# Gathering an expert's tokens with the row parts stationary and the pick moving, in every step of a mixture-of-experts loop

**Trace summary.** One profiled execution on the slowest core, in us unless ns is written; L12 is line 12 of the kernel. 1 busy time (PEld: TensorE's weight loads), 2 busy tenths in 40 slices (PEclk: granted clock), 3 DMA queues, 4 the chain that ended last, 5 costly groups with the idle time before them and its releaser, 6 DMA issues.

```text
span 1073.2 us, 14429 instructions
## 1 busy us (share of the span) xinstructions
PE 1047.9 (98%) x5874; PEld 493.4 (46%) x5874; DVE 271.8 (25%) x755; ACT 166.0 (15%) x298; POOL 17.4 (2%) x26
## 2 busy tenths in 40 slices
PE   9999999999999999999999999999999999999997
PEld 7873544444444444444444444434444333334466
DVE  6673611111111111111111111111111111111143
ACT  3631411111111110011111011111111011001134
POOL 1100200000000000000000000000000000000001
PEclk9999999999999999999999999999999999999999
DMA  9976899999999999999999999999999999999931
GB/s 328 379 289 245 316 423 431 428 431 429 429 431 431 426 428 431 431 433 432 431 429 429 429 429 427 431 429 430 431 432 434 431 431 431 431 423 428 423 142 41
DMA packets 28667, 426.97 MB, mean 398 GB/s; under 512 B 4480, under 2 KB 5504, under 8 KB 10200
## 3 DMA queue, kind: packets, MB, share of 16 engines
q1 hardware_dynamic: 28632, 426.45, 94.2%
HBM read 424.61 MB, written 1.43 MB: 397 GB/s over the span
## 4 chain that ended last, share of the span: by engine, by line
PE 81%; DMA 18%; DVE 1%; ACT 0%; issue 0%; SPq 0%; ACTq 0%
PE bank L1592 31%; PE bank L1628 18%; DMA ring<-in_w 17%; PE bank L1499 5%; PE bank L1259 4%; PE bank L1480 3%; PE bank L1703 3%; PE bank L1340 3%; PE bank L1526 2%; PE bank L1608 2%; PE bank L1491 2%; PE bank L1272 1%; PE bank L1615 1%; PE bank L1570 1%; PE bank L1426 1%; PE bank L1483 1%
## 5 line engine op out<-in xcount | busy, mean ns | idle before, releaser
L1592 PE MATMUL bank<-ring,xgT 128*64 128x512 f32 x2040 | 445.7, 593 | 13.5 <-DMA ring<-in_w 13.3
L1592 PEld LDWEIGHTS bank<-ring,xgT 128*64 128x64 f32 x2040 | 146.1, 137 | 294.3 <-issue 266.0
L1628 PE MATMUL bank<-ring,actT 128*64 128x512 f32 x1024 | 233.6, 599 | 0.4 <-ACT actT L692 0.4
L1140 DVE TENSOR_SCALAR wpick<-slot_no,pos,share 128x128 f32<-128x128 f32 (+1 forms) x96 | 27.1, 339 | 378.6 <-PE bank L1592 378.6
L1628 PEld LDWEIGHTS bank<-ring,actT 128*64 128x64 f32 x1024 | 68.0, 136 | 115.0 <-issue 110.6
L690 ACT ACTIVATE sig<-gmin 128x512 f32<-128x512 f32 x32 | 20.1, 630 | 438.6 <-DVE gmin L1146 438.6
L1078 DVE TENSOR_TENSOR xgT<-bank,vecT 128x512 f32<-128x512 f32 x32 | 22.1, 691 | 208.8 <-PE bank L1491 208.0
L1499 PE MATMUL bank<-wpickT,y 64*128 64x256 f32 x528 | 66.2, 390 | 0.5 <-ACT y L706 0.5
L1499 PEld LDWEIGHTS bank<-wpickT,y 64*128 64x128 f32 x528 | 48.3, 187 | 31.6 <-issue 26.0
L703 ACT ACTIVATE y<-bank 128x512 f32<-128x512 f32 x31 | 18.5, 597 | 227.3 <-PE bank L1628 227.3
L1146 DVE TENSOR_SCALAR gmin<-bank 128x512 f32<-128x512 f32 x32 | 22.1, 692 | 106.3 <-PE bank L1592 106.3
(11 more groups left out here) (289 smaller groups left out, 614.3 us busy)
## 6 DMA issues: line engine op xcount, KB each, us to landing
ring<-in_w SPq DMA_DIRECT2D x53, 4096.0 KB, 33.9
ring<-in_w SPq DMA_DIRECT2D x85, 2048.0 KB, 31.1
w_in<-in_w_in SPq DMA_DIRECT2D x3, 2048.0 KB, 13.3
w_out<-in_w_out SPq DMA_DIRECT2D x1, 4096.0 KB, 23.9
w_pg<-in_w_pg SPq DMA_DIRECT2D x4, 1024.0 KB, 23.6
w_in<-in_w_in SPq DMA_DIRECT2D x3, 512.0 KB, 6.9
h<-in_x_prompt SPq DMA_DIRECT2D x1, 1024.0 KB, 8.7
w_pp<-in_w_pp SPq DMA_DIRECT2D x1, 1024.0 KB, 9.1
```

The costliest lines, as they stand in the source:

```text
L1140: ins = dve.tensor_scalar(wpick[0:rows, t, :], slot_no[0:rows, :], pos[0:rows, t, bass.ds(i, 1)], share[0:rows, t, bass.ds(i, 1)], ALU.is_ ...
L1592: ins = pe.matmul(bank[part][r, :], xgT[:, (k % FOUR) * W1_QUADS + k // FOUR, :], w[:, c:c + HALF], start=False, stop=(k == W1_SLOTS - 1), ...
L1628: ins = pe.matmul(bank[2][CAP * m:CAP * (m + 1), :], actT[:, half:half + CAP], pair[:, c:c + HALF], start=(f == 0), stop=(f == FF // P - 1 ...
```

**Old kernel.**

| | before |
|---|---|
| median of 3 runs | 1075.96 us (1074.65 to 1076.16) |
| span of the profiled execution | 1073.2 us |
| TensorE matmul (PE) busy | 1047.9 us (98%) |
| weight load (PEld) busy | 493.4 us (46%) |
| VectorE (DVE) / ScalarE (ACT) busy | 271.8 us (25%) / 166.0 us (15%) |
| chain of waits, by engine | PE 81%, DMA 18%, DVE 1% |
| HBM read | 424.61 MB |

**Task.**

```python
def moe(x, w_r, b_r, w1, b1, w2, b2):          # x is rmsnorm(h), 264 x 1024
    logits = xt.astype(F32) @ w_r.astype(F32) + b_r.astype(F32)
    top_v, top_i = lax.top_k(logits, TOP_K)     # 4 of 32
    gw = jax.nn.softmax(top_v, axis=-1)
    combine = jnp.sum(jax.nn.one_hot(top_i, N_EXPERTS, dtype=F32) * gw[..., None], axis=1).astype(x.dtype)
    out = jnp.zeros_like(xt)
    for e in range(N_EXPERTS):
        hdn = xt @ w1[e] + b1[e]                # 1024 x 2048
        gate = jnp.minimum(hdn[:, :D_FF_EXPERT], SWIGLU_LIMIT)
        up = jnp.clip(hdn[:, D_FF_EXPERT:], -SWIGLU_LIMIT, SWIGLU_LIMIT)
        act = (up + 1.0) * gate * jax.nn.sigmoid(SWIGLU_ALPHA * gate)
        out = out + combine[:, e:e + 1] * (act @ w2[e] + b2[e])     # 1024 x 1024
    return out.reshape(B, T, D)
```

**Change tried.** Every step gathers as step 0 did: for each of eight 64-column blocks of bank 3, the row parts (128 x 128, every fourth feature) are the stationary operand and the pick (64 columns, bf16) moves. The result is feature-major, so the row gather, ScalarE's copy to `sig` and the four transposes in W2 go, with their semaphores.

```diff
--- before.py
+++ after.py
@@ -72,7 +72,6 @@
     EMBED_BLOCK = 3
     WARM_UP = 7
     IDLE_BANKS, EARLY_SLOT = ((4, 5), (7, 6)), 4
-    TURN_AT = 2
     PARTS = 3
 
     with ExitStack() as ctx:
@@ -183,7 +182,6 @@
         ahead = h[:, 0:2, :].rearrange("p t d -> p (t d)")
         xs_quads = xs_parts[:].rearrange("p (j r q) -> p j r q", r=P, q=FOUR)
         act_rows = gmin[:].rearrange("p (r q) -> p r q", q=4)
-        xg_rows = sig[:].rearrange("p (r q) -> p r q", q=FOUR)
         wr = past_wr[:, 0:KD * NE].rearrange("p (k e) -> p k e", k=KD)
 
 
@@ -278,8 +276,6 @@
         pick_ready = sem("pick_ready")
         wpick_ready = sem("wpick_ready")
         gathered = sem("gathered")
-        rows_copied = sem("rows_copied")
-        gathered_turned = sem("gathered_turned")
         xgT_ready = sem("xgT_ready")
         b1_pick_ready = sem("b1_pick_ready")
         gate_made = sem("gate_made")
@@ -690,10 +686,6 @@
                 act.activation(sig[:], gmin[:], ACT.Sigmoid, scale=ALPHA).then_inc(sig_ready, 1)
                 act.wait_ge(act_turned, i + 1)
                 act.activation(actT[:], bank[1][:], ACT.Copy).then_inc(actT_ready, 1)
-                if not last:
-                    act.wait_ge(act_ready, i + 1)
-                    act.wait_ge(gathered, i + 2)
-                    act.activation(sig[:], bank[3][:], ACT.Copy).then_inc(rows_copied, 1)
                 act.wait_ge(wpick_turned, i + 2)
                 act.wait_ge(spread, i * 2 + 2)
                 act.wait_ge(h_added, i + NT + 2)
@@ -1072,9 +1064,9 @@
                                   expert_pick[0:PARTS * NE, bass.ds(step, 1)], None, ALU.mult
                                   ).then_inc(b1_pick_ready, 1)
 
-            def make_xgT(step, made):
-
-                dve.wait_ge(made, step if made is gathered_turned else step + 1)
+            def make_xgT(step):
+
+                dve.wait_ge(gathered, step + 1)
                 dve.tensor_tensor(xgT[:], bank[3][:].rearrange("p (k s) -> p k s", k=KD),
                                   g_ffn_wide, ALU.mult).then_inc(xgT_ready, 1)
 
@@ -1093,7 +1085,7 @@
             for m in range(2):
                 ins = dve.tensor_copy(wpick[:, :, CAP * m:CAP * m + NE], cw)
             ins.then_inc(wpick_ready, 1)
-            make_xgT(0, gathered)
+            make_xgT(0)
 
             link(dve.tensor_reduce(rounds[:, 0:1], bank[2][:, 3 * NE:4 * NE], AX.X, ALU.max))
             for r in range(1, MAX_ROUNDS):
@@ -1133,7 +1125,6 @@
             def step(i, last):
 
                 if not last:
-                    dve.wait_ge(gathered, i + 1)
                     make_pick(i + 1)
                 dve.wait_ge(slots_free, i * SLOTS + EARLY_SLOT + 1)
                 for t, rows in TILES:
@@ -1156,7 +1147,7 @@
                 dve.tensor_tensor(gmin[:], uclip[:], sig[:], ALU.mult).then_inc(act_ready, 1)
                 add_samples(i * 2 + 2, i + NT + 1)
                 if not last:
-                    make_xgT(i + 1, gathered_turned)
+                    make_xgT(i + 1)
                 if not last:
                     make_b1_pick(i + 1)
 
@@ -1458,9 +1449,9 @@
             residual_in(IDLE_BANKS[1])
 
 
-            def gather_first():
-
-                pe.wait_ge(pick_ready, 1)
+            def gather(step):
+
+                pe.wait_ge(pick_ready, step + 1)
                 for c in range(KD):
                     dst = bank[3][:, c * CAP:(c + 1) * CAP]
                     for t in range(2):
@@ -1471,26 +1462,6 @@
                                     pick[0:32 * PARTS, 2, :], start=False, stop=True, skip_group_check=True)
                 ins.then_inc(gathered, 1)
 
-            def gather(step):
-
-                pe.wait_ge(pick_ready, step + 1)
-                for t in range(2):
-                    for q in range(PARTS):
-                        for m in range(2):
-                            pe.matmul(bank[3][CAP * m:CAP * (m + 1), :], pick[:, t, :], x_parts[:, q, t, halves(m)],
-                                      start=(t == 0 and q == 0), stop=False, skip_group_check=True)
-                for m in range(2):
-                    ins = pe.matmul(bank[3][CAP * m:CAP * (m + 1), :], pick[0:32 * PARTS, 2, :],
-                                    xs_parts[0:32 * PARTS, halves(m)], start=False, stop=True, skip_group_check=True)
-                ins.then_inc(gathered, 1)
-
-            def turn_gathered(step):
-
-                pe.wait_ge(rows_copied, step)
-                for q in range(FOUR):
-                    ins = pe.transpose(bank[3][:, q * P:(q + 1) * P], xg_rows[:, :, q], ident[:])
-                ins.then_inc(gathered_turned, 1)
-
             def scatter(blocks=range(KD // 2), last=False):
 
                 for c in blocks:
@@ -1532,7 +1503,7 @@
             pe.wait_ge(parts_h, 4)
             pe.wait_ge(xs_h, 3)
             pe.wait_ge(xs_low_ready, 2)
-            gather_first()
+            gather(0)
             pe.wait_ge(b2_in, 32)
             pe.wait_ge(b1_placed, 16 * 4 * PARTS)
             def step(period, phase, tail=False):
@@ -1616,8 +1587,6 @@
                 ins.then_inc(wpick_turned, 1)
                 pe.wait_ge(actT_ready, i + 1)
                 for j in range(W2_SLOTS):
-                    if j == TURN_AT and not (tail and phase == LAST - 1):
-                        turn_gathered(i + 1)
                     if j % 2 == 0:
                         pair = filled(W1_QUADS, j // 2)
                     for q in range(2):
```

**Estimate beforehand.** The prediction took the weight stream to bound the expert loop, 12.58 MB a step at 430 GB/s, 29.2 us. Only two gathers behind the last wait counted: 1075.96 - 0.9 = 1075.1 us, range 1073.6 to 1076.6.

**Outcome.** Run time stayed within half a per cent, up by 0.42%.

| | before | after |
|---|---|---|
| median of 5 runs | 1075.96 us (1074.60 to 1076.66) | 1079.78 us (1079.46 to 1080.71) |
| span of the profiled execution | 1073.2 us | 1078.9 us |
| ratio of the times | | 1.0042, 95% interval 1.0030 to 1.0055 |
| matmuls and weight loads of TensorE, each | 5874 | 7052 |
| mean granted clock of TensorE | 0.998 | 0.987 |

The change makes the kernel 3.8 us slower by the medians, where 0.9 us less was forecast, 1075.1 us in a range of 1073.6 to 1076.6. The ratio's interval excludes 1.

A forecast was written before the change was run, and what follows sets the result against it.

The forecast's parts named there:

- The gather's own cost: In each expert-loop step, the 56 narrow matmuls added by the change were taken to cost 1.95 us, as in step 0.
- the gain of TensorE: Each of 31 steps: 1.63 us row gather plus 0.75 transposes removed, 1.95 added; about 0.43 us gained, 13 in all.
- the four transposes in the midst of W2: In each expert-loop step, removing them was to save TensorE 0.75 us.
- That a faster TensorE, bound by the weights, only waits longer: In the expert loop, TensorE would reach the end of the ring's lead sooner and then wait longer for weights.
- The bytes and their rate stay, the last whole quad still lands at about 956 us: Late in the loop, the weight stream would be unchanged, its DMA queue already full; the earlier wait ended at 956.41 us.
- What is behind that wait counts, two gathers: After the last whole-quad wait, remaining steps run without a wait; two gathers save 2 x 0.43 = 0.9 us.
- The way to slower that was named: In the loop, the 56 matmuls cost 3.9 us, twice step 0; two gathers pay 3 us, giving 1079.0; slower's chance 0.06.

**Why the prediction was wrong.**

**Main cause.** The gather of 56 matmuls made TensorE's loop body of five steps too long to stay loaded: 1,981 instructions instead of 1,601. It was then fetched from memory in every turn, 60 packets of 16 KB instead of 28, through the DMA engines that were already busy all the time with the weights, and the weights bound the kernel late in the loop. The last whole quad of weights landed 5.46 us later. Shown with the work held equal: a version with the changed form of the gather, cut to 16 matmuls a step so that its body is 1,581 instructions, took 1073.36 us, and with some 370 instructions of already satisfied waits added 1080.20 us, 6.8 us more. Shown with the gather left alone: the kernel before, with 190 such instructions added, took 1080.34 us against 1075.82, and its step without a wait stayed at 27.57 us.

**The gather's own cost: a little too dear.** The forecast took 1.95 us for the new gather in each step and 0.43 us as the gain of TensorE. The gather took 1.86 us in the loop, and a step without a wait fell from 27.57 to 26.85 us, so the gain was 0.72 us. The terms that were mis-sized: the gather itself, by 0.09 us; the four transposes in the midst of W2, which had cost 0.83 us by the starts of the groups around them (W2 with them 7.75 us, alone 6.92), not their 0.75; and the turn of the activations ahead of the gather, which became 0.1 us shorter.

**That a faster TensorE, bound by the weights, only waits longer: right.** The waits for whole quads grew from 1.4 us to mostly 1.7 to 2.5 us, with short ones of about 0.5 us in the step after the clock had fallen, and nothing of what TensorE gained ahead of the last wait came through.

**"The bytes and their rate stay, the last whole quad still lands at about 956 us": this step failed.** The bytes of the weights stay, but instructions came on top, and the wait for the quad ended at 961.87 us instead of 956.41. Where the stream sets the pace, eight steps took 236.00 us (725.87 to 961.87) instead of 233.76 (722.65 to 956.41), 29.50 us a step instead of 29.22. The lines of these two earlier waits, before and after:

```profile
722.65 7.09 PE L1592 MATMUL bank<-ring,xgT 128*64 128x512 f32 x32 [1.43 <-DMA ring<-in_w]
```

```profile
725.87 7.09 PE L1563 MATMUL bank<-ring,xgT 128*64 128x512 f32 x32 [1.66 <-DMA ring<-in_w]
```

The 16 extra packets in the stretch from 690 to 956 us are 0.26 MB, about 0.6 us at 430 GB/s: spread evenly over the 16 DMA engines they would be too little. But a load waits for the last of its 16 landings, and the packets delayed half of them. Of the quad's 5.46 us, 0.61 are in its first landing (951.10 us instead of 950.49), a difference that is there from the start of the loop and does not grow; the other 4.85 are spread, 10.73 us instead of 5.88, with eight landings within 0.89 us of the first and eight more than 9 us behind. One fetch put one of these late landings back by about 1.5 us (1.3 to 1.8 for the seven fetches between 545 and 679 us in the kernel before). An estimate from that: the 14 packets fetched between the waits at 725.87 and 961.87 us, over eight landings, make 14 x 1.5 / 8 = 2.6 us, and the eight steps took 2.24 us more than before. That the fetches run on eight of the 16 engines is inferred from the landings. The Trainium skill says of this, in "DMA: Bandwidth & Descriptors", section "Why a DMA increments its semaphore by 16 and not by 1", that only the full 16 means that all data has landed; the trace agrees: the last of the 16 landings is at 961.83 us, and TensorE goes on at 961.87.

**"What is behind that wait counts, two gathers", 0.9 us less: this failed too.** From the last wait to W2 of the last step it took 66.65 us instead of 66.40. Two steps were 0.72 us shorter, 1.44 in all, but the longer last wait, 2.54 us instead of 1.44, was followed by TensorE at the lower of its two clocks (granted 0.50 from 962.10 to 965.40 us): the next 32 matmuls took 8.78 us instead of 7.09, and 1.69 us were given back. This term, too, the forecast did not have. The sum for the profiled executions is 5.46 + 0.25 = 5.7 us, which is the difference of their spans. Between the medians it is 3.8 us: the executions of one kernel differ by 1 to 3 us, and the profiled one of the changed kernel, 1080.71 us, is the slowest of its five.

**The way to slower that was named did not happen.** It was a gather twice as dear in the loop as in step 0; it cost 1.86 us there. The instruction count of the loop, which decided, was nowhere in the sum. Chances of 0.06 for slower were too few, as the sum left out everything but the operands' path.

**What stays open.** The full gather in a body short enough to stay loaded was not tried: the five steps of the body come from the ring's five areas, so it would need another way to go round the ring. The time that it would take is therefore not measured; the cut gather's 1073.36 us, 0.2% under the kernel before, shows only that the changed form does no harm by itself. In the version with 16 matmuls and some 370 added instructions the same estimate, again for 14 packets, gives 2.6 us for eight steps, and they took 3.1 us more than without; so the estimate is right to about half a microsecond. Why a packet sets a landing back by 1.5 us, when the packet itself takes 1.07 (the median of the 60), is not shown. The stops of TensorE at the jumps, 2.0 to 2.2 us each, did not set the time: the loads' first landings did not come later through the loop, and with the third row part left out, 160 added instructions made 14.8 us of further stops and only 0.2 us of time.

**What to carry to other kernels.**

Count the instructions of an unrolled loop body before trading few wide matmuls for many narrow ones: the trade can win on the engine and lose by the code. The profile shows it in two places, the instruction queue's packets and idle time that ends with "issue" at the loop's jump; read the queue's packets in a late stretch, where the bodies that stayed loaded here had none. And where a stream already takes all the DMA time, look at the landings of a load one by one: here 0.26 MB of instructions were paid not at the mean rate but at the pace of the slowest half.

**What was not expected of the hardware.**

A loop body of 1,601 TensorE instructions drew no instruction packets in its second and third turns; one of 1,791 was fetched again in every turn. The Trainium skill, "Runtime: NRT & Kernel Launch", section "Instruction fetch mechanics", gives TensorE an instruction memory of 128 KiB or 2048 instructions, refilled in blocks of 16 KiB, and says that a taken branch to code outside the current window of two pages has to wait for a fetch. The blocks agree (0.98 MB in 60 packets). The stops at the jumps, 2.0 to 3.6 us, agree for the long bodies alone: the body of 1,601 instructions, far longer than two blocks, jumped back with no fetch and no stop. The same section calls the cost of crossing a block mostly hidden, and here it was not, as the fetches ran beside a saturated stream and the kernel lost 4.5 us with 190 instructions added and no change in its work. The limit was also met below 2048: the body of 1,791 was beyond it.

Each instruction fetch leaves a lasting mark on a saturated stream. Each put one of a load's 16 landings back by about 1.5 us, and in the changed kernel none of them caught up again between 400 and 960 us: late in the loop the last landing came 10.73 us behind the first instead of 5.88, while eight of the 16 stayed within 0.89 us of it.

A wait of 1.4 us in the loop never lowered TensorE's clock before the change (32 matmuls in 7.09 us behind each). Behind waits of 1.9 to 2.7 us the same 32 matmuls often took 8.5 to 8.8 us. So an engine that became faster than its stream lost 1.7 us at a time, which is free in the middle of the loop and was not free behind its last wait.
